# Products of 256 columns that read and write 16 columns of each token half in turn, with the weights' base moved by 64 bytes

## The diff under test

For a moving operand of two dimensions and 256 columns, `turned` makes the pattern 8 x 2 x 16: columns 0 to 15, then 128 to 143, then 16 to 31, then 144 to 159, and so on. The sum in PSUM is written by the same pattern, so that every column lands where it did. Operands of 2 x 256 and of 272 columns keep their order. The two weight buffers move up by 64 bytes (0.0625 KB), and so all products read their weights 64 bytes further on; the activations stay where they were.

```diff
-        HI = at("hi", 32, [P, 2, 16, P], F32R)
-        LO = at("lo", 49, [P, 2, 16, P], F32R)
+        HI = at("hi", 32.0625, [P, 2, 16, P], F32R)
+        LO = at("lo", 49.0625, [P, 2, 16, P], F32R)
...
+            def turned(t):
+
+                if len(t.shape) == 3:
+                    return t
+                if t.shape[1] == T:
+                    return t.rearrange("p (h j e) -> p j h e", h=2, e=16)
+                return t
+
             def prod(ph, i, p, xh, xl, out, groups=None, bank_wait=None, between=None,
                      lo_at=None, inputs=None, each=1, needs=None):
...
-                        o = out(k)
-                        mm(o, HI[:, slot, k, 0:P], xh(k), start=first, stop=False)
-                        mm(o, HI[:, slot, k, 0:P], xl(k), start=False, stop=False)
-                        ins = mm(o, LO[:, slot, k, 0:P], xh(k), start=False, stop=last)
+                        o, h, l = turned(out(k)), turned(xh(k)), turned(xl(k))
+                        mm(o, HI[:, slot, k, 0:P], h, start=first, stop=False)
+                        mm(o, HI[:, slot, k, 0:P], l, start=False, stop=False)
+                        ins = mm(o, LO[:, slot, k, 0:P], h, start=False, stop=last)
```

## The program it belongs to

```
z_rec = h @ w_in[:, :REC_COLS];  z_rest = h @ w_in[:, REC_COLS:]        # first block, tokens x 2048
merged = sigmoid(ga) * (y_a @ w_pa) + sigmoid(gb) * (y_b @ w_pb);  out = merged @ w_o
a, b = split(h @ w_up);  x = x + g2 * ((silu(dwconv_grid(a)) * b) @ w_down)
proj = einsum('btd,de->bte', u, w_in_2)                                   # second block
y = einsum('bte,ed->btd', mixed, w_out_2)
```

## Baseline

| what | value |
|---|---|
| time, median of 3 (lowest, highest) | 2262.55 us (2261.36, 2270.67) |
| profiled execution, its time | 2258.12 us |
| its span | 2256.3 us |
| TensorE matmuls, busy | 2204.1 us (98%), 18378 |
| TensorE weight loads, busy | 2123.9 us (94%), 18378 |
| VectorE busy | 1631.6 us (72%) |
| ScalarE busy | 995.0 us (44%) |
| granted TensorE clock, mean | 0.994 of full speed |
| DMA, hardware queue | 56.4% of 16 engines' span, 467.59 MB |

### Profiler output for the unedited kernel

One profiled execution on the slowest core, in us unless ns is written; L12 is line 12 of the kernel. 1 busy time (PEld: TensorE's weight loads), 2 busy tenths in 40 slices (PEclk: granted clock), 3 DMA queues, 4 the chain that ended last, 5 costly groups with the idle time before them and its releaser, 6 DMA issues.

```text
span 2256.3 us, 48536 instructions
## 1 busy us (share of the span) xinstructions
PE 2204.1 (98%) x18378; PEld 2123.9 (94%) x18378; DVE 1631.6 (72%) x2517; ACT 995.0 (44%) x1402; POOL 8.4 (0%) x18
## 2 busy tenths in 40 slices
PE   4999999999999999989999999999999999999999
PEld 3788888999999999979999999999999999999999
DVE  3465565899988666998888888875556766767764
ACT  3332222455553443454444444444445444444453
POOL 0000000000000000000000000000000000000000
PEclk8999999999999999999999999999999999999999
DMA  9955565444458677985555555555556444444454
GB/s 405 389 231 205 190 231 207 165 140 148 147 212 329 251 270 278 357 332 189 200 187 186 195 197 195 194 198 200 192 189 225 150 156 161 149 156 160 149 178 139
DMA packets 69514, 475.66 MB, mean 211 GB/s; under 512 B 7728, under 2 KB 9776, under 8 KB 18384
## 3 DMA queue, kind: packets, MB, share of 16 engines
q1 hardware_dynamic: 68688, 467.59, 56.4%
q0 software_dynamic: 768, 7.26, 0.9%
HBM read 469.58 MB, written 5.24 MB: 210 GB/s over the span
## 4 chain that ended last, share of the span: by engine, by line
PE 88%; DVE 4%; DMA 2%; issue 2%; ACT 1%; DVEq 0%; ACTq 0%; SPq 0%
PE acc L847 83%; PE aux L847 5%; DMA raw<-wts 2%; DVE lo L1235 1%; DVE raw L1245 1%; ACT hi L477 0%; PE aux L1130 0%; ACT xc L521 0%; DVE hxu L1252 0%; ACT n L718 0%; DVE n L1591 0%; DVE hx L1298 0%; PE aux L945 0%; PE aux L951 0%; DVE u L1656 0%
## 5 line engine op out<-in xcount | busy, mean ns | idle before, releaser
L1235 DVE TENSOR_TENSOR lo<-raw,hi 128x1024 fp32r<-128x1024 f32 (+1 forms) x714 | 809.5, 1167 | 181.9 <-ACT hi L477 177.7
L477 ACT ACTIVATE hi<-raw 128x1024 fp32r<-128x1024 f32 (+1 forms) x714 | 693.6, 1012 | 300.8 <-PE acc L847 234.6
L847 PE MATMUL acc<-hx,hi 128*128 128x256 f32 (+1 forms) x3040 | 641.3, 309 | 3.3 <-DVE lo L1235 1.4
L847 PEld LDWEIGHTS acc<-hx,hi 128*128 128x128 f32 x3040 | 486.5, 188 | 39.3 <-issue 2.8
L847 PE MATMUL acc<-hxu,hi 128*128 128x256 f32 x2816 | 480.9, 277 | 8.6 <-DVE hxu L1252 8.5
L847 PE MATMUL acc<-hx,lo 128*128 128x256 f32 (+1 forms) x1520 | 465.4, 306 | 0.0
L847 PEld LDWEIGHTS acc<-hxu,hi 128*128 128x128 f32 x2816 | 425.2, 188 | 9.8 <-issue 8.5
L847 PE MATMUL acc<-hxu,lo 128*128 128x256 f32 x1408 | 389.3, 276 | 0.0
L847 PE MATMUL acc<-u,hi 128*128 128x272 f32 (+1 forms) x2048 | 381.8, 288 | 0.0
L847 PEld LDWEIGHTS acc<-u,hi 128*128 128x128 f32 x2048 | 318.2, 189 | 4.3 <-issue 2.5
L847 PEld LDWEIGHTS acc<-hx,lo 128*128 128x128 f32 x1520 | 285.7, 188 | 16.7
(11 more groups left out here) (299 smaller groups left out, 2296.9 us busy)
## 6 DMA issues: line engine op xcount, KB each, us to landing
raw<-wts SPq DMA_DIRECT2D x389, 1024.0 KB, 4.8
raw<-wdown SPq DMA_DIRECT2D x64, 704.0 KB, 4.1
xc<-xct SPq DMA_DIRECT2D x1, 4096.0 KB, 12.3
rawx<-wts SPq DMA_DIRECT2D x2, 1024.0 KB, 24.6
x<-xct SPq DMA_DIRECT2D x1, 2048.0 KB, 10.8
park<-x POOLq DMA_DIRECT2D x1, 2048.0 KB, 11.0
xf<-park POOLq DMA_DIRECT2D x1, 2048.0 KB, 9.3
outt<-outs SPq DMA_DIRECT2D x16, 128.0 KB, 3.7
```

The lines of the kernel that those rows point to most:

```text
L477: A.activation(HI[:, slot, a:b, 0:P], RAW[:, p % 4, a:b, :], ACT.Copy).then_inc(hi_half, 1)
L847: return pe.matmul(*a, **k)
L1235: V.tensor_tensor(LO[:, slot, a:b, 0:P], RAW[:, p % 4, a:b, :], HI[:, slot, a:b, 0:P].bitcast(F32), ALU.subtract).then_inc(lo_half, 1)
```

## On the chip

Change in run time: +3.2%.

The changed kernel takes 2335.62 us (median of 8, 2334.35 to 2337.06) against 2261.29 us before (median of 8): a ratio of 1.0323, 95% interval 1.0311 to 1.0335. It is 74 us slower. The profiled execution of the changed kernel took 2345.41 us, some 10 us over its median.

What follows compares the result with a forecast made beforehand. The prediction took TensorE to bound the kernel. Removing 6.5 ns from each of 13,632 matmuls would save 89 us; it expected somewhat over half, about 55 us, giving 2207 us, range 2165 to 2295.

Steps and rivals of the forecast that it cites:

- a loss of 6.5 ns in each 256-column matmul: Down stage: 113.2 ns start to start against 106.7 ideal; removing it all from 13,632 matmuls would save 89 us.
- That TensorE bounds the kernel: Where the change acts, the matmuls of prod are 83% of the chain and TensorE hardly waits.
- That a phase between the moving columns and the weights is at work: In SBUF, weights lie 64 bytes in phase against activations; their reads and the moving columns' reads meet.
- the sign: 256-column matmuls get faster, likeliest by about 55 us; faster by over 0.5% was given 0.6.
- The prediction's sign of a collision: 272-column matmuls lose more with the same weights, 126.7 ns against 113.3, which looked like two TensorE streams meeting in SBUF.
- The two halves: Weights' move and turned reading: together they alter the phase and the moving reads' rhythm, likeliest gaining about 55 us.
- The rival: 256-column matmuls: more meetings with weight loads, or 16-column pieces costing; further 6.5 ns each, 2350 us; slower given 0.28.
- its three causes: 256-column matmuls: rhythm meets weight loads more often, or 16-column pieces cost in reading or in PSUM; together 6.5 ns.
- The term for the unturned products: Products of 272 and 512 columns may win or lose some 7 ns each, 10 us over 1,536 attention matmuls.

## Looking back

### Why the prediction was wrong

The prediction was 2207 us, faster, by the removal of somewhat over half of a loss of 6.5 ns in each 256-column matmul. The kernel became 74 us slower, 2335.62 us.

**The main cause.** The changed kernel reads its moving columns from SBUF in pieces of 16 columns (64 bytes) from two halves in turn, and so in the up stage a 256-column matmul takes 119.9 ns from start to start in place of 113.2, at the same granted clock and with the same number of matmuls. With the columns read in turned order and the sum written plainly the kernel took 2336.93 us; with the sum written in turned order and the columns read plainly, 2262.72 us, as before. Jumps between the halves are not the whole of it: the same interleaving in pieces of 64 columns (256 bytes), with three jumps in a matmul where there were fifteen, took 2266.65 us beside 2269.20 us before. Whether the order of the 64-byte lines within 256 bytes decides, or that 256 bytes are read without a break, no run tells apart.

**That TensorE bounds the kernel** was right. Its distance from matmul to matmul goes straight into the time: 4224 matmuls of the up stage at 6.6 ns more give the stage's 27.8 us. VectorE's busy time is as before, 1633.1 us (1631.6), and no wait was added. (The stretch in which the prediction read VectorE busy for 428 of 500 us begins at 950 us, some 55 us before the up stage; nothing hangs on it.)

**That a phase between the moving columns and the weights is at work** was right. With the weights moved by 64 bytes, and nothing else, the kernel took 2320.87 us beside 2262.48; with 128 bytes 2295.13 us and with 256 bytes 2263.64 us, beside 2269.20 in both cases. The phase thus seems to count modulo 256 bytes.

**The step that failed is the sign.** The prediction took the 6.5 ns that a matmul takes over the 106.7 ns of 256 columns, at one column per clock and 2.4 GHz, for a collision that a new rhythm was likely to lessen, and gave that 0.6. No row of the kernel before said so. The new rhythm kept the 6.5 ns and added 6.7. Moving the weights did not lessen the loss either: of the three moves that were tried with plain reading, 64 and 128 bytes were slower than the kernel before and 256 bytes the same. The prediction's sign of a collision, that 272-column matmuls lose more (126.7 ns where their columns alone would take 113.3), did not answer to the move: they lasted 290 ns in the mean after it, 291 before. Whether anything of the 6.5 ns can be had no run here shows.

**The two halves were taken for a pair that fits.** The prediction let the weights' move and the turned order work to one end. They do not add: the move alone costs 58 us, the turned order alone 74 (2336.94 us), both 74 (2335.62). With pieces of 16 columns the move has no effect left, neither good nor bad.

**The rival was sized nearly right and weighed too low.** The prediction's other way out was that the new rhythm meets the weight loads more often, or that pieces of 16 columns cost something in reading or in PSUM. It priced that at a further 6.5 ns on 13,632 matmuls, named 2350 us, and gave slower 0.28. In the up stage 6.7 ns were measured, and the time is 2336 us; of its three causes the one in PSUM showed no cost. The sum came out lower because part of the matmuls had less to lose: the kernel before runs at two paces, 113.2 ns and a slower one of 117.6. In the attention its 1536 matmuls of 256 columns ran at the slower one in part; the two rows below lie 21 matmuls apart, 2.47 us. The change lengthened that stage by 5.2 us, 3.4 ns for each.

```profile
1776.32 0.28 PE L847 MATMUL acc<-u,lo 128*128 128x256 f32 x1
...
1778.79 0.28 PE L847 MATMUL acc<-u,lo 128*128 128x256 f32 x1
```

**The term for the unturned products** (that the weights' move gives or takes some 7 ns from each, 10 us in the attention) was empty. Products of 272 columns stayed at 290 ns (291 before), those of 2 x 256 at 399 (398 before), although their weights moved by the 64 bytes as well.

The Trainium skill, page "TensorE: Matmul & The Clock Gate", section "Step-by-step: what each phase is for", gives TensorE two independent read ports for the columns and the weights, and says that loading the next weights takes no read bandwidth from the running matmul. That alone does not account for the runs: moving the weights by 64 bytes, with no other line touched, changed the pace by 5.4 ns per matmul (113.2 to 118.6). The Trainium skill, page "Advanced Engine Details and Errata", section "PSUM Cachelines", says that any non-contiguous pattern slows matmuls significantly, and wants every two elements together; writing by pieces of 16, which meets the second and not the first, took 113.3 ns in the up stage beside 113.2, so the first is not borne out here.

What stays open: no run took the weight loads away, so that the reads of columns meet the reads of weights is inferred from the fact that the place of each matters and that the two interact, and is not shown. Moving the weights also moves where ScalarE and VectorE write them, and no run parts the two. Why the cost comes as a few fixed paces, and what puts a stage on the slower of two, is not known either.

### What to carry to other kernels

Where matmuls follow each other with a weight load each and TensorE is never idle, the start of the weights relative to the moving columns can be worth a percent or two: here 64 bytes cost 2.3% and 128 bytes 1.1%. Measure the four positions within 256 bytes with nothing else changed, and judge by matmuls per stretch at equal clock, in several stages and over several executions, since one layout can have two paces. If columns are to be interleaved, pieces of 256 bytes were free here and pieces of 64 and 128 were not; in PSUM pieces of 16 columns were free. A loss over the ideal pace is no evidence that a rearrangement will lessen it: ask whether the present one is already the best of its kind.

### What the runs showed of the hardware that was not expected

- Where the weights lie in SBUF changes the pace of the matmuls: in the up stage 113.2 ns at the old place and 256 bytes further, 118.6 ns at 64 bytes. At 128 bytes up ran at 117.6 ns, but another stage of the same execution at 113.1.
- The paces are a few steps: about 113, 117.6, 118.6 and 120 ns, and 123.5 ns in the down stage of one execution. Plain reading at the old place has two of them, 113.2 and 117.6.
- A pace can last through a stage and differ in the next execution. The kernel that only wrote in turned order ran its down stage at 117.6 ns; the kernel before did the same stage at 113.2, and their medians agree within 0.1%. A pace of the stage is thus not settled by the layout alone. The 123.5 ns of the changed kernel followed a wait of 1.8 us and a fall of the clock (0.77 in the mean of 7 us); with the turned order alone the same wait and fall (0.76) were followed by 120 ns.
- Writing a sum in PSUM by 16 columns of either half in turn costs nothing that could be measured: ratio 1.0007, 0.9979 to 1.0035.
